# Stick-breaking sums as two passes over a rounded and a low part of the logarithms

## The diff under test

The logarithms of a head, now written in place of `e1`, are rounded by a ScalarE copy into `s_high` (fp32r), and VectorE writes the difference, again rounded to fp32r, into `s_low`. The sums become two products for each one before, one with `s_high` and one with `s_low`, with `suffix` and `ones` in rounded copies (`sum_sides`, made once). `s_high` and `s_low` exist once, so the split of a head waits for the sums of the head before it, which is in the other lane. The order puts the split in at 10 units and the sums at 15 at the earliest (11 before), at least 4 units after the split, and counts the sums as 5.5 units, not 7.5.

```diff
-    WORK = {"stick_logits": 3, "stick_sums": 7.5, "stick_values": 3, "head_square": 1.5}
+    WORK = {"stick_logits": 3, "stick_sums": 5.5, "stick_values": 3, "head_square": 1.5}
...
+    split_for, summed = [None], {None}
...
     def stick_breaking(h, lane):
...
         o.add("stick_keep", h, lane)
-        yield from o.until(sent + 11)
+        yield from o.until(sent + 10)
+        while split_for[0] not in summed:
+            yield
+        o.add("stick_split", h, split_for[0])
+        split_for[0] = h
+        yield from o.until(max(sent + 15, o.clock + 4))
         b = own()
         o.add("stick_sums", h, lane, b)
+        summed.add(h)
...
-            s_flat = sb("s_flat", [P, 2, 3 * STICK], F32, scope)
+            s_flat = sb("s_flat", [P, 2, 2 * STICK], F32, scope)
+            s_high, s_low = (sb(n, [P, STICK], F32R, scope) for n in ("s_high", "s_low"))
+            sum_sides = sb("sum_sides", [P, 2, P], F32R, scope)
...
             def stick_sums(h, lane, three):
-                sums, lk = three_banks[lane], stick_tiles(lane)[2]
+                sums, both = three_banks[lane], (s_high, s_low)
                 for bank in three:
                     own(bank)
-                e.wait_ge(*at["stick_keep", h])
+                e.wait_ge(*at["sum_sides"])
+                e.wait_ge(*at["stick_split", h])
                 for part in (slice(0, 512), slice(512, 1024), slice(1024, STICK)):
-                    mm(sums[:, part], cst("suffix"), lk[:, part], True, False)
+                    for n, keep in enumerate(both):
+                        mm(sums[:, part], sum_sides[:, 0], keep[:, part], n == 0, False)
                 for i in range(TB - 1):
                     for later in range(i + 1, TB):
-                        t = mm(stick_keys(sums, i, later), ones, stick_keys(lk, later, later), False, later == TB - 1)
+                        for n, keep in enumerate(both):
+                            t = mm(stick_keys(sums, i, later), sum_sides[:, 1], stick_keys(keep, later, later), False,
+                                   n == 1 and later == TB - 1)
                 t.then_inc(*pe.done(("stick_sums", h)))
...
             def norm_kv(bank):
                 root(s_o[:, 0], bank, 1)
+                f(sum_sides[:, 0], cst("suffix"), ACT.Copy).then_inc(*act.done())
+                f(sum_sides[:, 1], ones, ACT.Copy).then_inc(*act.done("sum_sides"))
...
+            def stick_split(h, before):
+                e.wait_ge(*at["stick_keep", h])
+                if before is not None:
+                    e.wait_ge(*at["stick_sums", before])
+                f(s_high, stick_tiles(h % 2)[1], ACT.Copy).then_inc(*act.done(("stick_high", h)))
...
             def stick_keep(h, lane):
-                lg, e1, lk = stick_tiles(lane)
+                lg, e1 = stick_tiles(lane)
                 e.wait_ge(*at["stick_ln", h])
-                stt(lk, lg, 0.0, e1, ALU.max, ALU.add).then_inc(*dve.done(("stick_keep", h)))
+                stt(e1, lg, 0.0, e1, ALU.max, ALU.add).then_inc(*dve.done(("stick_keep", h)))
+
+            def stick_split(h, before):
+                e.wait_ge(*at["stick_high", h])
+                tt(s_low, stick_tiles(h % 2)[1], s_high.bitcast(F32), ALU.subtract).then_inc(
+                    *dve.done(("stick_split", h)))
```

More of the change, by code:

```diff
@@ L712, in build @@
         mod = sb("mod", [P, 64])
-        rows = sb("rows", [8, 2, T])
         amul = sb("amul", [P, 16])
@@ L726, in build @@
                                             for n in ("g_q", "g_v", "g_dec", "g_u", "g_attn"))
+            g_rows = sb("g_rows", [8, 2, T], F32, scope)
             g_w, g_o, g_sig = g_v, g_q, g_dec
@@ L760, in build @@
                                            for n in ("m_o", "m_ga", "a_out", "m_qk", "aux"))
+            m_rows = sb("m_rows", [8, 2, T], F32, scope)
             m_h, m_gm = a_q, a_out
@@ L822, in build @@
         ident, ones, halves = cst("ident"), cst("ones"), cst("halves")
-        beta_row, g_row = rows[:, 0], rows[:, 1]
+        beta_row, g_row = g_rows[:, 0], g_rows[:, 1]
         gcol, bcol, negg, bexp, kdec, glast = (cols(i) for i in range(1, 7))
-        m_row, rm_row = rows[:, 0], rows[:, 1]
+        m_row, rm_row = m_rows[:, 0], m_rows[:, 1]
         ricol, wscol = cols(1), cols(2)
@@ L840, in stick_tiles @@
         def stick_tiles(lane):
-            return [s_flat[:, lane, STICK * i:STICK * i + STICK] for i in range(3)]
+            return [s_flat[:, lane, STICK * i:STICK * i + STICK] for i in range(2)]
         def stick_keys(x, i, j):
@@ L1732, in scalar_program @@
                 turn_copy=turn_copy, turn=turn, stick_abs=stick_abs, stick_ln=stick_ln,
-                stick_weights=stick_weights, sb_z=sb_z, sb_split=sb_split, rope_tables=rope_tables, norm_3=norm_3,
+                stick_weights=stick_weights, stick_split=stick_split, sb_z=sb_z, sb_split=sb_split, rope_tables=rope_tables, norm_3=norm_3,
                 soft=soft, soft_turn=soft_turn, ml_copy=ml_copy, sigmoid_a=sigmoid_a, sigmoid_b=sigmoid_b,
@@ L2350, in vector_program @@
                 delta_norm_b=delta_norm_b, add_gated=add_gated, norm_kv=norm_kv, norm_q=norm_q, head_norm=head_norm,
-                stick_scale=stick_scale, stick_keep=stick_keep, stick_after=stick_after, stick_out=stick_out,
+                stick_scale=stick_scale, stick_keep=stick_keep, stick_after=stick_after, stick_split=stick_split, stick_out=stick_out,
                 sb_gate=sb_gate, sb_split=sb_split, rope_tables=rope_tables, norm_3=norm_3, rope_add=rope_add,
```

## The computation

```python
def _sb_mixer(h, k_sh, v_sh, w_in, q_gain, w_out):
    ...
    for blk in range(T // Q_BLOCK):
        s0 = blk * Q_BLOCK
        end = s0 + Q_BLOCK
        ...
        logits = jnp.einsum("bhtd,bhsd->bhts", q[:, :, s0:end], kb) * (Dh ** -0.5)
        ...
        mask = s_idx[None, :] < t_idx[:, None]
        log_keep = jnp.where(mask, jax.nn.log_sigmoid(-logits), 0.0)
        after = jnp.sum(log_keep, axis=-1, keepdims=True) - jnp.cumsum(log_keep, axis=-1)
        wts = jnp.where(mask, jnp.exp(jax.nn.log_sigmoid(logits) + after), 0.0)
        outs.append(jnp.einsum("bhts,bhsd->bhtd", wts, vb))
```

## Where the time went without the edit

| what | value |
|---|---|
| time, median of 3 runs | 3254.98 us |
| the profiled execution's own time | 3252.36 us |
| span of the profiled execution | 3250.6 us |
| TensorE products, busy | 2676.2 us (82%) |
| TensorE weight loads, busy (overlap the products) | 1562.8 us (48%) |
| VectorE, busy | 1613.5 us (50%) |
| ScalarE, busy | 984.7 us (30%) |
| GpSimd, busy | 1449.0 us (45%) |
| granted TensorE clock, mean | 0.957 |

### Profiler output for the unedited kernel

The page is one execution under the profiler, slowest core; times in us unless marked ns, Lnnn a source line. Parts: engine busy times, 40 slices in busy tenths (PEclk is TensorE's granted clock), DMA queues, the critical chain, the costliest instruction groups (busy, mean ns, idle before and its releaser), DMA issues.

```text
span 3250.6 us, 27490 instructions
## 1 busy us (share of the span) xinstructions
PE 2676.2 (82%) x9628; PEld 1562.8 (48%) x9628; DVE 1613.5 (50%) x3060; ACT 984.7 (30%) x1796; POOL 1449.0 (45%) x1256
## 2 busy tenths in 40 slices
PE   4887789798999899969999867777777777777778
PEld 2576678566556567746557642223222222222223
DVE  4565654322342242333222387786884488444442
ACT  3543422444455344533224311111111111111111
POOL 1342332232002223201013357777777777777774
PEclk8899999899999999978999989999999999999999
DMA  4322202222001122101012269999999999999997
GB/s 183 113 95 85 96 15 87 69 66 70 20 20 46 59 68 78 47 26 39 14 65 90 72 231 409 409 409 407 409 400 409 409 410 398 408 409 410 409 409 308
DMA packets 183766, 664.52 MB, mean 204 GB/s; under 512 B 20176, under 2 KB 21584, under 8 KB 183504
## 3 DMA queue, kind: packets, MB, share of 16 engines
q0 software_dynamic: 147456, 536.94, 41.5%
q1 hardware_dynamic: 36176, 125.84, 11.8%
HBM read 660.60 MB, written 2.10 MB: 204 GB/s over the span
## 4 chain that ended last, share of the span: by engine, by line
DMA 21%; PE 14%; POOL 8%; DVE 6%; issue 4%; ACT 1%; ACTq 0%; DVEq 0%; POOLq 0%
PE three_banks L923 8%; DMA late_rows<-in_down,p_misc 7%; PE two_banks L923 7%; DMA early_rows<-in_up,p_misc 5%; DMA early_rows<-in_down,p_misc 4%; POOL late_rows L2405 4%; POOL early_rows L2405 4%; DMA late_rows<-in_up,p_misc 4%; DVE late_rows L2333 2%; DVE early_rows L2333 1%; DVE p_scr L1745 1%; DVE p_misc L2299 0%; DMA raw<-in_w_tiles 0%; ACT m_ga L1309 0%; DVE p_misc L2240 0%
## 5 line engine op out<-in xcount | busy, mean ns | idle before, releaser
L2373 POOL TENSOR_TENSOR w_low<-raw,w_high 128x1024 fp32r<-128x1024 f32 (+1 forms) x156 | 379.1, 2432 | 1239.6 <-ACT w_high L1309 1239.5
L923 PE MATMUL three_banks<-late_rows,p_misc 128*128 128x512 f32 x1088 | 537.5, 621 | 162.5 <-DMA late_rows<-in_up,p_misc 124.9
L923 PE MATMUL three_banks<-early_rows,p_misc 128*128 128x512 f32 x960 | 471.3, 619 | 147.1 <-DMA early_rows<-in_up,p_misc 107.3
L923 PE MATMUL two_banks<-x_high,w_high 128*128 128x512 f32 x1168 | 515.0, 441 | 52.0 <-ACT g_dec L1309 17.9
L923 PE MATMUL two_banks<-x_low,w_high 128*128 128x512 f32 x1168 | 474.6, 406 | 0.0
L923 PE MATMUL two_banks<-x_high,w_low 128*128 128x512 f32 x1168 | 473.8, 406 | 0.0
L2333 DVE CUSTOM_DVE_ANT_0 late_rows<-late_rows,two_banks 128x1024 f32<-128x1024 f32 x272 | 329.6, 1218 | 225.7 <-DMA late_rows<-in_down,p_misc 225.6
L923 PEld LDWEIGHTS three_banks<-late_rows,p_misc 128*128 128x128 f32 x1088 | 189.2, 191 | 502.1 <-DMA late_rows<-in_up,p_misc 316.6
L2333 DVE CUSTOM_DVE_ANT_0 early_rows<-early_rows,two_banks 128x1024 f32<-128x1024 f32 x240 | 290.9, 1218 | 206.8 <-DMA early_rows<-in_down,p_misc 197.2
L1309 ACT ACTIVATE p_misc<-const,p_misc 128x128 f32<-128x128 f32 x512 | 190.4, 398 | 623.3 <-PE three_banks L923 593.3
L923 PEld LDWEIGHTS three_banks<-early_rows,p_misc 128*128 128x128 f32 x960 | 166.9, 191 | 436.8 <-DMA early_rows<-in_up,p_misc 276.8
(11 more groups left out here) (331 smaller groups left out, 3171.2 us busy)
## 6 DMA issues: line engine op xcount, KB each, us to landing
raw<-in_w_tiles SPq DMA_DIRECT2D x162, 512.0 KB, 3.5
raw<-in_w_ada_T SPq DMA_DIRECT2D x48, 512.0 KB, 4.3
late_rows<-in_down,p_misc POOLq DMA_INDIRECT x272, 14.6
late_rows<-in_up,p_misc POOLq DMA_INDIRECT x272, 15.0
early_rows<-in_down,p_misc POOLq DMA_INDIRECT x240, 14.3
early_rows<-in_up,p_misc POOLq DMA_INDIRECT x240, 14.8
xT<-in_xT SPq DMA_DIRECT2D x1, 2048.0 KB, 10.9
g_q<-in_w_ada_T SPq DMA_DIRECT2D x1, 2048.0 KB, 16.2
```

The costliest lines, as they stand in the source:

```text
L923: return e.matmul(o, l, r, start=start, stop=stop)
L2373: e.tensor_tensor(low, raw_tile(slot, n), high.bitcast(F32), ALU.subtract).then_inc(*pool.done(("weights", m), ("raw_free", slot, use)))
```

## Forecast, written ahead of the run

The prediction took TensorE to bound the stretch of the sixteen heads: 30 us saved by shorter sums, less 5 for narrow products and 5 for waits, is 20 us, so 3235 us, range 3222 to 3247.

## Measured

Slower: a run takes 1.4% more time than it did.

The changed kernel takes 3300.56 us (median of 4 runs, 3297.69 to 3302.3) against 3255.41 us before: a ratio of 1.0138, 95% interval 1.0121 to 1.0156. It is 45 us slower, where about 20 us less was forecast.

What follows compares the result with a forecast made beforehand.

Steps and rivals of the forecast that it cites:

- That TensorE sets the pace of the stretch: Sixteen stick-breaking heads, about 800 to 1022 us: TensorE busy 57.45 of 60 us, so time saved moves the whole end.
- That the sums get 1.9 us shorter for each head, less 5 us in all for narrow products: Each head's sums: 4.3 us become 2.4 us in two rounded passes, 30 us for sixteen, less 5 for narrow products.
- That the split fits into idle ScalarE and VectorE time: Per head, a ScalarE copy and a VectorE subtraction: 20 and 24 us for sixteen, which both engines have idle.
- the longer chain: Between logarithms and sums of each head: 2.8 us and two hand-overs more; about 5 us of new TensorE waits expected.
- That the order has linear steps enough to fill: In the heads, sums come four units later, filled with linear products, of which many are left; about 5 us of waits.
- The strongest way to the slower side: Sums wait on the shared split, 2 us each head, and clock falls: about 3264 us; slower by over 0.2%, chance 0.05.

## Looking back

### Why the prediction was wrong

The main cause of the loss is the split of the logarithms, one ScalarE copy of 1.27 us and one VectorE subtraction of some 1.5 us for each head: with the new order and the passes in place but no split the kernel took 3252.2 us, and with the split (a pair of tiles for each lane) 3289.9 us, 37 us more. Without the split, both passes went over the same rounded logarithms. In the order of before, the same split cost 46 us by the ratios (3276.8 against 3232.9 us): the kernel is slower than before even there, and the shares below hold for adding the order first. The account by ratios to the kernel before, times 3256 us:

- the rounded passes: 22 us less (passes alone in the old order, 3232.9 us)
- the new order: 20 us more (passes in the new order, 3252.2 us)
- the split on ScalarE and VectorE: 37 us more (3289.9 us)
- the pair of tiles shared by the lanes: some 10 us more (3300.6 us), with intervals that overlap; with own pairs the low part was also zero
- in all 45 us more, as measured

**That TensorE sets the pace of the stretch: right.** The prediction read this from TensorE being busy 57.45 us of 60, and the passes alone moved the end by 22 us. In the changed kernel it no longer holds: TensorE is busy 251 of the 310 us of the stretch, where it was 244 of 262.

**That the sums get 1.9 us shorter for each head, less 5 us in all for narrow products: right in size.** That made 25 us. The sums went from 4.3 to 2.6 us; sixteen times 1.7 us is 27 us, of which 22 us reached the end. The forecast counted twelve products narrower than 512 columns for each head; there are fourteen. What they cost over their columns is 4 to 5 us in all, as was assumed.

**That the split fits into idle ScalarE and VectorE time: this step failed.** The prediction set 20 us of copies and 24 us of subtractions against engines that were near half full, and gave the longer chain "about 5 us of new TensorE waits". The waits grew by 41 us (17.3 to 58.6), 12 us of which the new order brings by itself (29.2 us with full products and no split), and the granted clock of the stretch fell from 0.97 to 0.85. Half full engines were no cover, as each engine takes its instructions in the order laid down. With two rounded passes over the same rounded logarithms, and the copy and the subtraction executed in the old order, right behind the keep step, but read by nothing, the kernel took 3268.6 us against 3232.9 us without them: 36 us, although they were on no chain of data. Moved behind the sums, still unread, they cost 17 us (3250.3 us). TensorE's waits for the keep step were 12.1, 30.3 and 23.6 us in these three, over the same stretch. So in that order some 18 us come from the place behind the keep step, and 17 us stay in the later place. Some 10 us more come when the sums wait for the split (3276.8 us), which is the only part that the prediction had priced. That the 18 us are a copy which waits on ScalarE ahead of the other lane's Abs, and the 17 us a copy ahead of the other lane's Ln, is read from the timelines of one pair of heads; the subtraction moved along with the copy, and the two were not run apart. How the 37 us divide in the new order was not measured.

**That the order has linear steps enough to fill: this failed too, and was worth 20 us.** The forecast counted on many linear products to fill with, and not on how many of their steps a pair of heads now takes. Counted in the order as laid down, most pairs of heads now take 15 to 19 linear steps, where they took 6 to 9: the new order puts the split of a head down only behind the sums of the head before, and the sums four units behind the split. Of the 111 steps that follow the first logits, the kernel before had spent 66 at the last head's values and ran the others behind the heads; the changed kernel has spent all 111 before the sums of head 12. TensorE's timeline of the changed kernel at the end of the heads (start and length in us, tiles, shape, count, and in brackets the wait before):

```profile
1045.37 0.40 PE L934 MATMUL two_banks<-x_high,w_low 128*128 128x512 f32 x1
...
1051.42 0.77 PE L934 MATMUL three_banks<-s_high,sum_sides 128*128 128x512 f32 x1 [5.66 <-DVE s_low L1768]
...
1066.07 2.42 PE L934 MATMUL three_banks<-s_q,s_k 64*128 64x512 f32 x8 [0.78 <-DVE s_o L2046]
...
1073.27 2.42 PE L934 MATMUL three_banks<-s_q,s_k 64*128 64x512 f32 x8 [0.79 <-DVE s_o L2046]
...
1081.58 0.77 PE L934 MATMUL three_banks<-s_high,sum_sides 128*128 128x512 f32 x1 [5.90 <-DVE s_low L1768]
...
1096.53 2.34 PE L934 MATMUL three_banks<-s_flat,s_v 128*64 128x512 f32 x8 [0.68 <-ACT s_flat L1324]
1101.14 0.48 PE L934 MATMUL two_banks<-x_high,w_high 128*128 128x512 f32 x1 [2.28 <-ACT x_high L1324]
```

The last linear product of the layer starts at 1045.37 us, and none of the next layer is there before 1101.14 us: in between, from the sums of head 12 on, the heads run bare, and TensorE stands still while ScalarE and VectorE work on them. With full products and no split the same order took 3276.2 us against 3255.6 us. The cost is not all in the bare pairs: from 802 to 1000 us, ahead of them, the granted clock with passes and no split is 0.93 in the new order and 0.97 in the old one. How the 20 us divide between the bare pairs and this was not measured.

**The strongest way to the slower side: right in part, too small.** It named a wait of the sums for the shared split at every head, 2 us each, with the lower clock behind it, and 3264 us. TensorE did wait 27.3 us for the split in ten places, and the clock fell. But a pair of tiles for each lane, which takes the sharing away, gave back only some 10 us. The forecast left out what the copy does to the instructions behind it, and the steps that run out. It gave any slower result a chance of 5%, which was too little with a new instruction on each of two in-order engines for each of sixteen heads.

The Trainium skill, page "DVE: scalar operands, raw-bit mode, write accounting and state across instructions", section "5. Flops that outlive an instruction", calls VectorE's queue one in-order queue. The trace agrees: with the unread split behind the keep step, the sums of one head were done at about 871.8 us, but VectorE used them at 878.32 us only, although it stood idle for 2.36 and 1.34 us in between ahead of the other head's keep step and subtraction.

### What to carry to other kernels

An engine that is half idle can still be the wrong place for one more instruction: look at what stands behind it in that engine's order and when its input comes, not at the busy share. A copy that waits for another engine belongs behind everything that is ready before it. And in a kernel that fills waits with steps from a fixed store, count how many each stage takes: a longer distance spends them, and the last stages run with none.

### What the runs showed that was not expected

A copy and a subtraction for each head that nothing reads made a kernel of 3232.9 us 36 us slower in one place and 17 us slower in another, with nothing else changed but their place in the order.

The clock made waits dearer. In the run with the unread split behind the keep step, after a wait of 3.11 us the eighteen products of the sums took 5.14 us, where they took 2.83 us for the head before: 2.3 us more, at a granted clock of 0.50, the lower of the two levels (1.2 and not 2.4 GHz). In the changed kernel's timeline the logits of one head and of the next, behind a wait of 2.31 us, show the same:

```profile
873.63 2.42 PE L934 MATMUL three_banks<-s_q,s_k 64*128 64x512 f32 x8
878.36 4.63 PE L934 MATMUL three_banks<-s_q,s_k 64*128 64x512 f32 x8 [2.31 <-DVE s_o L2046]
```

The same eight products take 2.42 us at a granted clock of 1.00 and then 4.63 us at 0.50.

Of the narrow rounded products only those of 128 columns cost clearly more than their columns. Two pairs from the changed kernel's sums:

```profile
864.96 0.34 PE L934 MATMUL three_banks<-s_high,sum_sides 128*128 128x384 f32 x1
...
865.14 0.34 PE L934 MATMUL three_banks<-s_low,sum_sides 128*128 128x384 f32 x1
...
866.18 0.27 PE L934 MATMUL three_banks<-s_high,sum_sides 128*128 128x128 f32 x1
...
866.29 0.28 PE L934 MATMUL three_banks<-s_low,sum_sides 128*128 128x128 f32 x1
```

Products of 512 columns follow each other by 0.23 us and those of 384 by 0.18 us. The next product comes 0.11 us after one of 128 columns in four of six places, where the rate of the wide ones makes 0.06 us. All eighteen take 2.6 us, where 5120 columns at the rate of the wide ones make 2.3 us.
